# Normaliser columns kept beside the values, and the running maximum broadcast in fp32r, in the mLSTM branch of a decoder layer

## The edit

The value tile gets two more columns per head, set to one by GpSimd after x has been transposed and squared, so each value matmul is 258 columns wide and carries the row sums in its last columns; the three matmuls against `ones` are gone. The rows of `g_r` are split by VectorE into a high part (partitions 0 to 3) and a remainder (partitions 32 to 35) of a zeroed fp32r tile, and `pick`, now 128 partitions with ones in both places, broadcasts their sum in one fp32r matmul.

```diff
+VW = DV + 2
+OA = NA * VW
...
-        rows = sb("rows", [P, M, D])
-        va = rows[:, :, 0:NA * DV]
-        oa = rows[:, :, NA * DV:2 * NA * DV]
+        rows = sb("rows", [P, M, OA + NA * DV])
+        va = rows[:, :, 0:OA].rearrange("p m (h c) -> p m h c", c=VW)
+        oa = rows[:, :, OA:OA + NA * DV]
...
-        pick = sb("pick", [NA, NA, P])
+        pick = sb("pick", [P, NA, P], F32R)
-        ones = sb("ones", [P, 2])
+        g_parts = wif2[:, 0:S]
...
# GpSimd
-            pool.memset(pick[:, :, :], 0.0)
+            pool.memset(pick[:, :, :].bitcast(F32), 0.0)
...
+            pool.affine_select(out=pick[:, :, :], in_=pick[:, :, :], compare_op=ALU.not_equal, fill=1.0, base=-32,
                                pattern=[[-1, NA], [0, P]], channel_multiplier=1)
...
+            pool.wait_ge(x_turned, 8)
+            pool.memset(va[:, :, :, DV:VW], 1.0).then_inc(ones_made, 1)
# ScalarE
+            def keep_va(g):
+
+                act.wait_ge(w_used, 8 * g + 8)
+                h = 2 * (g - 8)
+                for m in range(M):
+                    last = act.activation(va[:, m, h:h + 2, 0:DV],
+                                          ps[:, 2 * (g % 2) + m, :].rearrange("p (h c) -> p h c", c=DV), ACT.Copy,
+                                          scale=rstd[:, m:m + 1])
+                last.then_inc(kept[g % 2], 1)
...
-                        keep_rows(b, va[:, :, N * (b - 8):N * (b - 8) + N])
+                        keep_va(b)
# VectorE
                 link(dve.tensor_tensor_scan(g_r[:, hi], a_r[:, hi], a_r[:, hi], m1[:, 0:1], ALU.max, ALU.max))
+                link(dve.tensor_copy(g_parts[0:NA, :], g_r[:, :]))
+                dve.tensor_tensor(g_parts[32:32 + NA, :], g_r[:, :], g_parts[0:NA, :].bitcast(F32), ALU.subtract)
...
                     dve.wait_ge(if_pe, 2)
+                    dve.memset(g_parts.bitcast(F32), 0.0)
# TensorE
-                        pe.matmul(ps[:, 4, 0:S], pick[:, h, :], g_r[:, :], start=True, stop=True).then_inc(st_made, 1)
+                        pe.matmul(ps[:, 4, 0:S], pick[:, h, :], g_parts, start=True,
+                                  stop=True).then_inc(st_made, 1)
...
+                            pe.wait_ge(ones_made, 1)
...
-                        for c, w, v in ((0, DV, va[:, :, DV * h:DV * h + DV]), (DV, 2, None)):
-                            v0, v1 = (v[:, 0, :], v[:, 1, :]) if v is not None else (ones[:, :], ones[:, :])
-                            pe.matmul(ps[:, 5, c:c + w], wt[:, h, 0:128], v0, start=True, stop=True)
-                            pe.matmul(ps[:, 6, c:c + w], wt[:, h, 128:256], v0, start=True, stop=False)
-                            last = pe.matmul(ps[:, 6, c:c + w], wt[:, h, 256:384], v1, start=False, stop=True)
-                        last.then_inc(sv_made, 1)
+                        v0, v1 = va[:, 0, h, :], va[:, 1, h, :]
+                        pe.matmul(ps[:, 5, 0:VW], wt[:, h, 0:128], v0, start=True, stop=True)
+                        pe.matmul(ps[:, 6, 0:VW], wt[:, h, 128:256], v0, start=True, stop=False)
+                        pe.matmul(ps[:, 6, 0:VW], wt[:, h, 256:384], v1, start=False, stop=True).then_inc(sv_made, 1)
```

More of the change, by code:

```diff
@@ L154, in build @@
         if_nat = sb("if_nat", [P, M, IF])
-        if_raw = rows[0:16, 0, 1024:1536].rearrange("p (a t) -> p a t", a=2)
-        gi = rows[0:NA, 0, 1536:2048].rearrange("p (a t) -> p a t", a=2)
-        t_e, t_l, lf, bcum = (rows[0:NA, 1, 1024 + S * i:1024 + S * i + S] for i in range(4))
+        if_raw = rows[0:16, 0, OA:OA + 512].rearrange("p (a t) -> p a t", a=2)
+        gi = rows[0:NA, 0, OA + 512:OA + 1024].rearrange("p (a t) -> p a t", a=2)
+        t_e, t_l, lf, bcum = (rows[0:NA, 1, OA + S * i:OA + S * i + S] for i in range(4))
         a_r, g_r, m_r = (gate_f[0:NA, 1024 + S * i:1024 + S * i + S] for i in range(3))
@@ L186, in build @@
         kept = [sem("kept0"), sem("kept1")]
-        mix_landed, c_landed, wif_landed, c_pool, g_turned, g_kept = (
-            sem(s) for s in ("mix_landed", "c_landed", "wif_landed", "c_pool", "g_turned", "g_kept"))
+        mix_landed, c_landed, wif_landed, c_pool, g_turned, g_kept, ones_made = (
+            sem(s) for s in ("mix_landed", "c_landed", "wif_landed", "c_pool", "g_turned", "g_kept", "ones_made"))
         first_landed = sem("first_landed")
@@ L262, in _ @@
             sp.wait_ge(ha_turned, 1)
-            sp.dma_start(rows[:, :, :], x_t).then_inc(xr_landed, 16)
+            sp.dma_start(rows[:, :, 0:D], x_t).then_inc(xr_landed, 16)
             with sp.Fori(1, NN) as n:
@@ L297, in _ @@
             pool.memset(half_pow[:, :], -0.5)
-            pool.memset(ones[:, :], 1.0)
             pool.memset(ones_r[:, :], 1.0)
             pool.memset(late[:, :], 0.0)
-            pool.memset(pick[:, :, :], 0.0)
+            pool.memset(pick[:, :, :].bitcast(F32), 0.0)
             link(pool.memset(add2[:, :], 0.0))
@@ L304, in _ @@
                                pattern=[[1, P]], channel_multiplier=-1)
-            pool.affine_select(out=pick[:, :, :], in_=pick[:, :, :], compare_op=ALU.not_equal, fill=1.0, base=0,
+            link(pool.affine_select(out=pick[:, :, :], in_=pick[:, :, :], compare_op=ALU.not_equal, fill=1.0, base=0,
+                                    pattern=[[-1, NA], [0, P]], channel_multiplier=1))
+            pool.affine_select(out=pick[:, :, :], in_=pick[:, :, :], compare_op=ALU.not_equal, fill=1.0, base=-32,
                                pattern=[[-1, NA], [0, P]], channel_multiplier=1)
@@ L393, in jobs @@
                         act.wait_ge(x_summed, 1)
-                    act.activation(gate_f[:, :], rows[:, m, :], ACT.Square,
+                    act.activation(gate_f[:, :], rows[:, m, 0:D], ACT.Square,
                                    accum_out=x_ss[:, m:m + 1]).then_inc(x_summed, 1)
```

## What the kernel has to compute

```python
xn = rms_norm(x, norm_mix)
proj = xn @ w_in                      # q, k, v, output gate, gate logits, MoBA q k v, branch gates
# mLSTM, per chunk and head
b = cumsum(lf)
log_d = where(causal, b[:, None] - b[None, :] + ig[None, :], -inf)
m_row = maximum(b + m, max(log_d, -1))
s = (q @ k.T) * exp(log_d - m_row[:, None])
num = s @ v + inter * (q @ C)
den = sum(s, -1) + inter * (q @ n)
h = num / maximum(abs(den), exp(-m_row))
...
merged = sigmoid(g_A) * (h_A @ W_A) + sigmoid(g_B) * (h_B @ W_B)
x = x + merged @ W_out
x = x + relu(rms_norm(x) @ W_up)**2 @ W_down
```

## Baseline

| what | before |
|---|---|
| median of 3 runs | 1386.83 us |
| span of the profiled execution | 1385.3 us |
| TensorE matmul (PE) busy | 1378.8 us, 100% |
| VectorE (DVE) busy | 739.6 us, 53% |
| ScalarE (ACT) busy | 625.2 us, 45% |
| GpSimd (POOL) busy | 19.9 us, 1% |
| DMA | 258.73 MB, mean 187 GB/s |
| chain that ended last | PE 99% |
| granted TensorE clock | 9 (90% or more) in all 40 slices |

### Its profile

How to read it: one execution, slowest core, us unless ns; L and a number is a source line. 1 busy time by engine, 2 the same in 40 slices (tenths; PEclk the granted TensorE clock), 3 DMA queues, 4 the chain that set the end, 5 groups by cost and what they waited for, 6 DMA issues and landing times.

```text
span 1385.3 us, 17331 instructions
## 1 busy us (share of the span) xinstructions
PE 1378.8 (100%) x6683; PEld 1157.2 (84%) x6683; DVE 739.6 (53%) x738; ACT 625.2 (45%) x713; POOL 19.9 (1%) x34
## 2 busy tenths in 40 slices
PE   9999999999999999999999999999999999999999
PEld 7888888888888888888888888888888888888887
DVE  5566555444654555555565656444445656554443
ACT  5545455455444444444454444333334444443332
POOL 1111000000000000000000000000000000000000
PEclk9999999999999999999999999999999999999999
DMA  8555555544656555555555555555565555555552
GB/s 276 189 191 184 182 166 168 167 152 152 236 194 205 185 184 193 199 182 182 183 186 186 189 192 188 183 199 195 187 198 190 185 182 182 184 203 190 187 206 92
DMA packets 132549, 258.73 MB, mean 187 GB/s; under 512 B 6250, under 2 KB 8340, under 8 KB 132244
## 3 DMA queue, kind: packets, MB, share of 16 engines
q1 hardware_dynamic: 130336, 257.97, 56.3%
q10 hardware_dynamic: 2164, 0.09, 0.1%
HBM read 255.94 MB, written 2.10 MB: 186 GB/s over the span
## 4 chain that ended last, share of the span: by engine, by line
PE 99%; DMA 0%; DVE 0%; ACT 0%; issue 0%; SPq 0%; ACTq 0%
PE ps L853 23%; PE ps L855 23%; PE ps L854 23%; PE ps L876 17%; PE ps L871 9%; PE ps L885 2%; DMA rows<-in_x_dram 0%; PE ps L905 0%; PE ps L953 0%; PE ps L1010 0%; PE ps L997 0%; PE ps L998 0%; PE ps L984 0%; PE ps L996 0%; PE ps L972 0%; PE ps L973 0%
## 5 line engine op out<-in xcount | busy, mean ns | idle before, releaser
L588 DVE TENSOR_TENSOR w_lo<-raw,w_hi 128x1024 fp32r<-128x1024 f32 x480 | 587.6, 1225 | 605.3 <-ACT w_hi L359 604.1
L359 ACT ACTIVATE w_hi<-raw 128x1024 fp32r<-128x1024 f32 x480 | 509.7, 1062 | 724.2 <-PE ps L855 527.0
L876 PE MATMUL ps<-xT,w_hi 128*128 128x512 f32 x1024 | 360.1, 398 | 0.0
L871 PE MATMUL ps<-xT,w_lo 128*128 128x256 f32 x1024 | 284.8, 281 | 0.0
L853 PE MATMUL ps<-w_hi,xT 128*128 128x512 f32 x640 | 254.9, 398 | 0.7 <-DVE w_lo L588 0.7
L855 PE MATMUL ps<-w_hi,xT 128*128 128x512 f32 x640 | 249.7, 390 | 0.0
L854 PE MATMUL ps<-w_lo,xT 128*128 128x512 f32 x640 | 249.2, 389 | 0.0
L876 PEld LDWEIGHTS ps<-xT,w_hi 128*128 128x128 f32 x1024 | 191.4, 188 | 45.8
L871 PEld LDWEIGHTS ps<-xT,w_lo 128*128 128x128 f32 x1024 | 193.3, 189 | 1.5
L853 PE MATMUL ps<-w_hi,merged 128*128 128x512 f32 x384 | 149.8, 390 | 0.0
L853 PE MATMUL ps<-w_hi,branch 128*128 128x512 f32 x384 | 149.5, 389 | 0.0
(11 more groups left out here) (174 smaller groups left out, 593.9 us busy)
## 6 DMA issues: line engine op xcount, KB each, us to landing
raw<-in_w_in_dram SPq DMA_DIRECT2D x79, 1024.0 KB, 5.0
raw<-in_w_up_dram SPq DMA_DIRECT2D x64, 1024.0 KB, 5.4
raw<-in_w_down_dram SPq DMA_DIRECT2D x64, 1024.0 KB, 5.0
raw<-in_w_out_dram SPq DMA_DIRECT2D x16, 1024.0 KB, 5.0
raw<-in_w_branch_b_dram SPq DMA_DIRECT2D x8, 1024.0 KB, 4.9
raw<-in_w_branch_a_dram SPq DMA_DIRECT2D x8, 1024.0 KB, 5.1
rows<-in_x_dram SPq DMA_DIRECT2D x8, 256.0 KB, 8.5
rows<-in_x_dram SPq DMA_DIRECT2D x1, 2048.0 KB, 8.0
```

The costliest lines, as they stand in the source:

```text
L359: act.activation(w_hi[:, k % RING, :, :], raw[:, k // 2, KH * (k % 2):KH * (k % 2) + KH, :], ACT.Copy).then_inc(hi_made, 1)
L588: dve.tensor_tensor(w_lo[:, k % RING, :, :], raw[:, k // 2, KH * (k % 2):KH * (k % 2) + KH, :], w_hi[:, k % RING, :, :].bitcast(F32), ALU. ...
L871: return pe.matmul(ps[:, q0 + j, 0:S], w_lo[:, s, i, w], xT[:, t, 0, :], start=False, stop=False)
L876: last = pe.matmul(ps[:, q0 + j, :], w_hi[:, s, i, w], xT[:, t, :, :].rearrange("p a c -> p (a c)"), start=t == 0, stop=t == KT - 1)
```

## Measured

Change in run time: -0.38%.

The changed kernel took 1381.89 us (median of 5 runs, 1381.83 to 1381.98) against 1386.83 us, a ratio of 0.9962 (95% interval 0.9952 to 0.9973): 4.94 us less. The profiled execution spans 1380.0 us against 1385.3.

The account below looks back on a forecast made before the run. TensorE was taken to bound the kernel where the change acts; 2.3 us from the ones matmuls and 1.8 us from the broadcast, together 4.1 us, gave 1382.7 us, range 1381.4 to 1384.8.

Parts of the forecast that it names:

- what it no longer issued came off the end: Work TensorE no longer issues should shorten the kernel almost one for one, counted by distances between starts, not durations.
- The value term: Per head, dropping the three matmuls against ones saves 0.58 us, so 4 x 0.58 = 2.3 us.
- the longer first product after the ones: First weight product after the ones matmuls, 0.48 against 0.39 us, was expected to stay as long behind the value matmuls.
- The extra columns: Two more columns on each value matmul were to cost a few hundredths of a us in all.
- The broadcast term: Per head, broadcasting the maximum in fp32r instead of 0.62 us gives back 0.45 us, so 4 x 0.45 = 1.8 us.
- The new matmul's own distance: The new fp32r broadcast of the maximum was put at 0.12 to 0.2 us between starts.
- No new wait: With VectorE under half busy and its added work under 1 us in all, no new wait was expected.
- The strongest way to the other side: Dearer float32/fp32r switch, or split chain making TensorE wait for VectorE's low parts, eats 4 us: about 1390 us; slower overall: 0.03.

## Review

### Why the prediction was right, and which term was short

The forecast was 1382.7 us, 4.1 us less than before; measured were 1381.89 us, 4.94 us less. TensorE set the time, and what it no longer issued came off the end: this held. Between 255 and 345 us it is busy for all 90 us in both kernels at a granted clock of 1.00 (the 2.4 GHz level). The main cause of the 4.94 us (1386.83 to 1381.89) is that TensorE's own stream is shorter at eight places. Per head, the stretch of scores and broadcast fell from 1.70 to 1.00 us and that of the value products from 2.20 to 1.54 us, each measured to the start of the second weight product behind it. With the widened values alone, the old broadcast kept, the kernel took 1384.80 us, and with the new broadcast alone 1384.53 us, against 1387.13 us of the kernel before in the same comparison: 2.33 and 2.60 us, together 4.93. These times have intervals of more than 1 us to each side; the distances in the traces are what shows the sizes.

The value term was forecast at 4 x 0.58 = 2.3 us, from the distance between the first product with ones and the next weight product. Its stretch gave 4 x 0.66 = 2.6 us in the trace; the kernel with this half alone gave 2.33 us. The missing 0.08 per head is one step that failed: the longer first product after the ones (0.32 us to the next start instead of 0.23) was expected to stay behind the value products. It does not. Behind the 258-column products the last value product and the first weight product take 302.83 to 303.50 = 0.67 us, which is what a 256-column float32 product (0.43) and a weight product (0.23) take anyway. It stays at 0.32 in the kernel that keeps two-column products. So it belongs to the short products in front of it, not to the return from float32 as such. The extra columns are nearly free, as forecast: a value product takes 302.39 to 302.83 = 0.44 us with 258 columns and 0.43 with 256.

The broadcast term was the one mis-sized: forecast 4 x 0.45 = 1.8 us, its stretch gave 4 x 0.70 = 2.8 us and the kernel with this half alone 2.60 us. The new matmul's own distance was right (259.55 to 259.75 = 0.20 us, forecast 0.12 to 0.2). What the forecast put at nothing lay on both sides of the old one, which read 4 partitions among matmuls that read 128. Ahead of it, the score matmul took 0.31 us to the next start (259.49 to 259.80) and takes 0.14 now; behind it, the first weight product took 0.34 (260.42 to 260.76) and takes 0.23 now. Of the 0.70 us per head, the rows make 0.38 to 0.39 and the type 0.31 to 0.32. That is shown by two kernels: with a float32 broadcast over 128 rows the stretch was 1.32 us (1383.15 us in all), and with the fp32r broadcast over only 36 rows it was 1.39 us (1383.55 us). The wider value matmuls were kept in both.

The Trainium skill, TensorEngine Tiling (Array Packing), section Key Properties, says that a change of the array's tiling mode drains TensorE. Whether a matmul over few rows is such a change, no run here shows. If it is, the traces agree in kind: the weight load of the 4-row matmul starts only with the matmul, and the one behind it leaves a gap of 0.33 us, while the load of a float32 broadcast over 128 rows starts 0.11 us ahead of its matmul. What is shown is the exposed loads and the 0.38 to 0.39 us; why few rows expose them stays open.

No new wait opened, as forecast. VectorE's clearing, copy and subtraction took 0.27, 0.28 and 0.42 us, each once; the subtraction ran at 110.97 us, and TensorE first reads its result at 259.55 us. TensorE's waits are the same three as before, all in the first 34 us. The strongest way to the other side, that a dearer switch or the split would eat the gain and leave about 1390 us, did not come about: the return after the fp32r broadcast costs 0.23 us, the usual distance of a weight product. Its figure did not come out of its own terms either: with the whole 4 us eaten the time is 1386.8 us, and nothing was named for the 3 us above that.

Counted by the two stretches the trace gives 5.4 us, while the times give 4.9. In the profiled executions the last weight product starts 5.28 us earlier (1376.37 against 1381.65 us), and 0.19 us of that is there at the first one (9.91 against 10.10 us), before anything changed is reached. Some of the gain is given back in the up projection, which the change does not touch. These are the same three weight products there, before and then after:

```profile
695.75 0.28 PE L871 MATMUL ps<-xT,w_lo 128*128 128x256 f32 x1
698.52 0.28 PE L871 MATMUL ps<-xT,w_lo 128*128 128x256 f32 x1
...
715.16 0.28 PE L871 MATMUL ps<-xT,w_lo 128*128 128x256 f32 x1
```

```profile
690.07 0.28 PE L889 MATMUL ps<-xT,w_lo 128*128 128x256 f32 x1
692.90 0.28 PE L889 MATMUL ps<-xT,w_lo 128*128 128x256 f32 x1
...
709.87 0.28 PE L889 MATMUL ps<-xT,w_lo 128*128 128x256 f32 x1
```

The changed kernel is 5.68 us ahead at the first of them and 5.29 at the last. Eight pairs of products take 2.77 us in the kernel before (695.75 to 698.52) and 2.83 after (690.07 to 692.90). Both kernels run at 2.77 us just ahead of this stretch and at 2.83 just behind it, at a granted clock of 1.00; the changed kernel, and each of the four of the experiments, passes to the slower pace some 56 pairs earlier. Why the pace changes, and why earlier, was not found. The rest fits the choice of the execution that was profiled: one of 1381.83 us has a span of 1380.0 us, 1.8 us less, so the span of 1385.3 us before belongs to an execution of about 1387.1 us, 0.3 above the median.

So the total came out nearer to the forecast than its terms. The two stretches fell by 5.4 us where 4.1 had been forecast, and a loss of 0.4 us that the forecast did not have hid part of that; without it the time would by estimate have been 1381.5 us (1381.89 less 0.39), at the lower end of the range of 1381.4 to 1384.8.

### What to carry to other kernels

On a kernel that TensorE bounds, price a small matmul in the stream by the distance from the matmul before it to the *second* large one behind it: its duration, and even its own distance, hide what it does to its neighbours. A matmul of few contraction rows between 128-row ones cost 0.38 to 0.39 us more here than the same one padded with zero rows, so pad it where the operands can be zeroed off the path. A sum over rows rides as two more columns of a product with the same stationary operand for about 0.01 us per product, where a two-column product of its own cost 0.14 to 0.22 us.

### What had not been expected of the hardware

- A 4-row or 36-row matmul among 128-row ones costs 0.38 us (4 rows, float32) or 0.39 us (36 rows, fp32r) beyond the one padded to 128 rows. With fp32r a bit under half of it lies ahead (the score matmul's distance is 0.31 us against 0.14) and the rest on the matmul itself (0.31 against 0.20) and on the product behind it (0.34 against 0.23). That the two cost the same suggests that leaving the full 128 rows matters and not their number, but the two sizes were run in different types.
- An fp32r broadcast over 128 rows leaves no trace on the product behind it (0.23 us to the next start); two-column float32 products lengthen it to 0.32 us. Why was not tried.
